# Latent keys and values moved from behind the index queries to behind the latent queries

**Trace summary.** The page is one execution under the profiler, slowest core; times in us unless marked ns, Lnnn a source line. Parts: engine busy times, 40 slices in busy tenths (PEclk is TensorE's granted clock), DMA queues, the critical chain, the costliest instruction groups (busy, mean ns, idle before and its releaser), DMA issues.

```text
span 840.9 us, 15667 instructions
## 1 busy us (share of the span) xinstructions
PE 827.7 (98%) x6316; PEld 771.7 (92%) x6316; DVE 604.7 (72%) x1076; ACT 463.4 (55%) x701; POOL 112.8 (13%) x133
## 2 busy tenths in 40 slices
PE   7999999999999999999999999999999999999996
PEld 6899999999899999988889999998998999999885
DVE  5675788987886877765675568888787687777554
ACT  5666866663446655543447477666535465555440
POOL 1503910006300000000000057000080000000000
PEclk9999999999999999999999999999999999999999
DMA  9959543444579676475847694433457776764731
GB/s 306 241 129 281 175 149 104 148 143 159 156 195 245 189 191 188 156 246 175 268 113 189 128 306 137 151 115 138 151 177 200 190 192 195 201 189 151 249 114 51
DMA packets 190264, 150.98 MB, mean 180 GB/s; under 512 B 32652, under 2 KB 164336, under 8 KB 189936
## 3 DMA queue, kind: packets, MB, share of 16 engines
q1 hardware_dynamic: 181120, 143.09, 57.3%
q10 hardware_dynamic: 9072, 6.90, 3.0%
HBM read 148.63 MB, written 1.06 MB: 178 GB/s over the span
## 4 chain that ended last, share of the span: by engine, by line
PE 95%; DVE 1%; DMA 1%; ACT 1%; SPq 1%; ACTq 1%; issue 0%; DVEq 0%
PE ps L661 29%; PE ps L663 28%; PE ps L662 28%; PE ps L940 3%; PE ps L952 2%; PE ps L971 2%; DMA raw<-w_in 1%; PE ps L719 1%; DVE w_lo L1477 1%; ACTq L1187 1%; ACT w_hi L1138 0%; PE ps L906 0%; PE ps L1037 0%; SPq L623 0%; ACT qm_t L1210 0%
## 5 line engine op out<-in xcount | busy, mean ns | idle before, releaser
L1477 DVE TENSOR_TENSOR w_lo<-raw,w_hi 128x2048 fp32r<-128x2048 f32 (+2 forms) x140 | 302.9, 2165 | 115.4 <-ACT w_hi L1138 115.3
L661 PE MATMUL ps<-xt_hi,w_hi 128*128 128x256 f32 x1232 | 345.4, 280 | 0.2 <-ACT iq_t L1163 0.2
L663 PE MATMUL ps<-xt_hi,w_lo 128*128 128x256 f32 x1232 | 341.0, 277 | 0.0
L662 PE MATMUL ps<-xt_lo,w_hi 128*128 128x256 f32 x1232 | 341.0, 277 | 0.0
L1138 ACT ACTIVATE w_hi<-raw 128x2048 fp32r<-128x2048 f32 (+3 forms) x142 | 252.7, 1784 | 80.6 <-PE ps L663 75.8
L661 PEld LDWEIGHTS ps<-xt_hi,w_hi 128*128 128x128 f32 x1232 | 231.6, 188 | 3.6 <-issue 2.4
L662 PEld LDWEIGHTS ps<-xt_lo,w_hi 128*128 128x128 f32 x1232 | 231.6, 188 | 0.0
L663 PEld LDWEIGHTS ps<-xt_hi,w_lo 128*128 128x128 f32 x1232 | 231.4, 188 | 0.0
L661 PE MATMUL ps<-w_hi,ht_hi 128*128 128x512 f32 x176 | 68.6, 390 | 0.0
L663 PE MATMUL ps<-w_hi,ht_lo 128*128 128x512 f32 x176 | 68.5, 389 | 0.0
L662 PE MATMUL ps<-w_lo,ht_hi 128*128 128x512 f32 x176 | 68.5, 389 | 0.0
(11 more groups left out here) (252 smaller groups left out, 1273.3 us busy)
## 6 DMA issues: line engine op xcount, KB each, us to landing
raw<-ffn_w_up SPq DMA_DIRECT2D x88, 512.0 KB, 5.1
raw<-w_in SPq DMA_DIRECT2D x84, 512.0 KB, 5.7
raw<-ffn_w_down SPq DMA_DIRECT2D x32, 512.0 KB, 4.3
raw<-w_branch SPq DMA_DIRECT2D x24, 512.0 KB, 4.3
raw<-w_out SPq DMA_DIRECT2D x16, 512.0 KB, 4.3
raw<-ffn_w_down SPq DMA_DIRECT2D x24, 256.0 KB, 3.0
decay<-decay_rows ACTq DMA_DIRECT2D x2, 1024.0 KB, 8.8
ln_g<-ln_g ACTq DMA_DIRECT2D x4, 512.0 KB, 3.7
```

Source lines behind the costliest of these rows:

```text
L661: pe.matmul(dst, a_hi, b_hi, start=first, stop=False)
L662: pe.matmul(dst, a_hi, b_lo, start=False, stop=False)
L663: return pe.matmul(dst, a_lo, b_hi, start=False, stop=last)
L1477: ins = dve.tensor_tensor(low, panel_raw(l, p)[0:n, cols], panel_hi(l, p)[0:n, cols].bitcast(F32), ALU.subtract)
```

**Old kernel.**

| what | value |
|---|---|
| time, median of 3 runs | 842.3 us (841.71 to 842.92) |
| the profiled execution's own time | 842.66 us |
| its span in the profile | 840.9 us |
| TensorE (PE) matmul busy | 827.7 us, 98% |
| VectorE (DVE) busy | 604.7 us, 72% |
| ScalarE (ACT) busy | 463.4 us, 55% |
| GpSimd (POOL) busy | 112.8 us, 13% |
| PE's share of the chain that ended last | 95% |
| mean granted TensorE clock | 0.998 |

**Computes.**

```python
z = x @ w_in
c_q, c_kv, k_rope, f_q, f_k, f_v, f_logit, s_q, s_k, s_v, i_q, i_k, i_w, gate_logit = _split_cols(z)
q = (_rmsnorm(c_q, q_norm) @ w_uq)      # latent queries
kv = (_rmsnorm(c_kv, kv_norm) @ w_ukv)  # latent keys and values: 8 heads x (64 + 64)
log_f = jax.nn.log_sigmoid(f_logit + b_forget)
# forgetting attention adds cumsum(log_f) differences to its scores
# sparse attention picks its keys by idx_logit = i_q . i_k
```

**Patch.** The panel of latent keys and values gets number 7 in place of 11, and forget keys, shared keys and index queries move up by one number each. TensorE computes keys and values right behind the latent queries, keys first, into banks 4 and 5, then values into banks 3 and 2; only the second value tile waits for the eviction of the queries' rotary part. The sums of the logarithms share bank 4, so they now wait for the evictions of keys and values (two by ScalarE, two by VectorE). ScalarE's DMA that spreads `decay` is issued after the evictions of the first sparse queries.

```diff
-A_AT, FV_AT, FQ_AT, UQ_AT, FK_AT, KEYS_AT, IQ_AT, UKV_AT, SQ_AT = 0, 2, 4, 6, 7, 9, 10, 11, 12
+A_AT, FV_AT, FQ_AT, UQ_AT, FK_AT, KEYS_AT, IQ_AT, UKV_AT, SQ_AT = 0, 2, 4, 6, 8, 10, 11, 7, 12
-B_VALUES = (2, 3)
+B_VALUES = (3, 2)
+B_NOPE_KEYS = (4, 5)
@@ mla_keys, TensorE
-                pe.wait_ge(s_mla_q_ready, at("mla_q_ready", l, NT))
                 pe.wait_ge(s_weights_lo, at("weights_lo", l, p + 1))
-                for t in range(NT):
-                    tok = slice(P * t, P * t + P)
-                    product(ps[:, B_VALUES[t], :], c_hi[:, 1, tok], c_lo[:, 1, tok], whi[:, 512:1024], wlo[:, 512:1024],
-                            True, True).then_inc(s_mla_kv_product, 1)
                 for j in range(4):
                     cols = slice(P * j, P * j + P)
-                    ins = product(ps[:, B_NOPE[j // 2], T * (j % 2):T * (j % 2) + T], whi[:, cols], wlo[:, cols],
+                    ins = product(ps[:, B_NOPE_KEYS[j // 2], T * (j % 2):T * (j % 2) + T], whi[:, cols], wlo[:, cols],
                                   c_hi[:, 1, :], c_lo[:, 1, :], True, True)
+                ins.then_inc(s_mla_kv_product, 1)
+                for t in range(NT):
+                    if t == 1:
+                        pe.wait_ge(s_mla_q_ready, at("mla_q_ready", l, 1))
+                    tok = slice(P * t, P * t + P)
+                    ins = product(ps[:, B_VALUES[t], :], c_hi[:, 1, tok], c_lo[:, 1, tok], whi[:, 512:1024], wlo[:, 512:1024],
+                                  True, True)
+                    if t == 0:
+                        ins.then_inc(s_mla_kv_product, 1)
                 ins.then_inc(s_panel_used, 1)
@@ decay_sums, TensorE
                 pe.wait_ge(s_log_forgets_ready, at("log_forgets_ready", l, 1))
+                pe.wait_ge(s_mla_kv_even_ready, at("mla_kv_even_ready", l, 2))
+                pe.wait_ge(s_mla_kv_odd_ready, at("mla_kv_odd_ready", l, 2))
@@ order of TensorE
                 mla_queries(l)
+                mla_keys(l)
                 feature_panel(l, FK_AT)
                 decay_sums(l)
                 feature_panel(l, FK_AT + 1)
                 feature_panel(l, KEYS_AT)
                 rope_operands(l)
                 feature_panel(l, IQ_AT)
-                mla_keys(l)
                 feature_panel(l, SQ_AT)
@@ ScalarE
                     if p == SQ_AT:
+                        spread_decay(l)
                         index_relu(l, 0)
...
                     if p == UKV_AT:
                         act.wait_ge(s_mla_kv_product, at("mla_kv_product", l, 1))
+                        act.activation(plain(km_t, 0), plain_psum(0, B_NOPE_KEYS), ACT.Copy).then_inc(s_mla_kv_even_ready, 1)
+                        act.wait_ge(s_mla_kv_product, at("mla_kv_product", l, 2))
                         act.activation(v_tok[:, 0, :], ps[:, B_VALUES[0], :], ACT.Copy).then_inc(s_mla_kv_even_ready, 1)
-                        act.wait_ge(s_panel_used, at("panel_used", l, UKV_AT + 1))
-                        act.activation(plain(km_t, 0), plain_psum(0), ACT.Copy).then_inc(s_mla_kv_even_ready, 1)
-                        spread_decay(l)
@@ VectorE
                     if p == UKV_AT:
-                        dve.wait_ge(s_mla_kv_product, at("mla_kv_product", l, 2))
+                        dve.wait_ge(s_mla_kv_product, at("mla_kv_product", l, 1))
+                        dve.tensor_copy(plain(km_t, 1), plain_psum(1, B_NOPE_KEYS)).then_inc(s_mla_kv_odd_ready, 1)
+                        dve.wait_ge(s_panel_used, at("panel_used", l, p + 1))
                         dve.tensor_copy(v_tok[:, 1, :], ps[:, B_VALUES[1], :]).then_inc(s_mla_kv_odd_ready, 1)
-                        dve.wait_ge(s_panel_used, at("panel_used", l, p + 1))
-                        dve.tensor_copy(plain(km_t, 1), plain_psum(1)).then_inc(s_mla_kv_odd_ready, 1)
```

More of the change, by code:

```diff
@@ L492, in by_head, with plain_psum @@
             return w.rearrange("p (h n) -> p h n", n=n)
-        def plain_psum(a):
-            return ps[HD * a:HD * a + HD, B_NOPE[0]:B_NOPE[1] + 1, :].rearrange("p b (j t) -> p (b j) t", j=2)
+        def plain_psum(a, banks=B_NOPE):
+            return ps[HD * a:HD * a + HD, banks[0]:banks[1] + 1, :].rearrange("p b (j t) -> p (b j) t", j=2)
         def plain(w, a):
```

**Forecast.** TensorE was taken to bound the stage, so only its waits count: 2.6 + 0.9 + 1.5 + 3.0 = 8.0 us a layer, two layers less 0.9 us of removed waits giving +15 us: 857 us, range 848 to 861.

**Effect.** Slower: a run takes 1.4% more time than it did.

The changed kernel takes 854.16 us (median of 4 runs, 852.68 to 854.80) against 842.35 us before: a ratio of 1.0141, 95% interval 1.0129 to 1.0153, slower. Its profiled execution has a span of 852.9 us, 12.0 more than before.

A forecast was written before the change was run, and what follows sets the result against it.

The forecast's parts named there:

- The first term: At the sums of the logarithms, TensorE waits for VectorE's late copies of keys and values: a stall of 2.6 us a layer.
- The follow-on wait on the next forget keys: The next forget keys need a bank that VectorE reads after one more half split: 0.9 us more a layer.
- The second term: Moved products no longer cover ScalarE's late eviction of the index queries: 1 to 2 us, summed as 1.5 a layer.
- The third term: `decay`, spread 5.8 us later, holds VectorE about 5 us before the second pair's maxima; TensorE loses about 3 a layer.

**Why it came out slower, as predicted, by less.**

**The main cause.** The change moved the latent keys and values up in TensorE's program, but left VectorE's and ScalarE's queues (each engine works through its own program in order) such that what TensorE needs next comes late. In the first layer VectorE evicted them at 56.1 to 58.0 us, behind a full split of 2.3 us, for which it first stood idle 3.6, and the rotation of the queries of 2.3; TensorE was done with all that it could do at 55.2. It idled 2.9 us in each layer, and behind that its granted clock was 0.50 for 6.8 us. In sum TensorE idled 6.9 us more (20.1 for 13.2) and was busy 5.1 us longer with the same products (832.8 for 827.7), which is the 12.0 us of the span. With only VectorE's queue reordered, those waits were gone and the ratio fell from 1.0141 to 1.0102, no further because 4.5 us of waits on ScalarE's eviction of the index queries took their place; with ScalarE's DMA copies of keys issued behind the evictions of the rotated parts as well, to 1.0026; with the spread of decay issued earlier too, to 0.9991. So putting three places in two queues right takes back the whole loss. How much belongs to each depends on the order in which they are mended, for each wait hid the next: the spread of decay, mended alone, gave 0.1%, less than the intervals, and as the last of three 0.35%.

The Trainium skill's page "TensorE: Matmul & The Clock Gate" (section "Architectural detail", on engine queue depths) says that ScalarE and VectorE take their instructions in strict order. The trace agrees: the keys, which VectorE takes at 48.4 us in the run where its copies stand first, were evicted at 56.1, behind work that had nothing to do with them.

**The first term, the wait at the sums: right.** 2.6 us a layer were forecast from the length of the split, the rotation and the copies; 2.9 were measured. The forecast end of the copies, 57.9 us, was met at 58.0. The follow-on wait on the next forget keys was put at 0.9 and measured 0.2 in one layer and none in the other, where the sums themselves ran slower; with the spread of decay moved alone, the sums ran at full clock and the wait was 0.7 in each layer. That the bank shared between keys and sums is not what matters was shown by giving the sums another bank: the wait moved one step on and grew to 3.8 us, and the time stayed (853.2 us).

**Missed: the clock.** The prediction added up waits at full clock, as if products always took the same time. In the profiled execution the clock was at half for 13.7 us in these stages, and the same products took 5.1 us longer over the span. The Trainium skill's page "TensorE: Matmul & The Clock Gate" (Part 1) says that a gate passes half or all of the clock's pulses by how busy the engine has lately been; the trace agrees, with 1.00 before the idle stretch and 0.50 behind it. By that rule an idle stretch of TensorE has a second price behind it, and that belonged in the sum. What it adds at the end is not isolated, though: between the executions of the changed kernel with a mean clock of 0.990 and of 0.995 the time differs by only 2.0 us, where 0.005 of an 853 us span is 4.3; and with part of the idle stretch filled the profiled execution had 6.8 us at half clock in place of 13.7, yet the median was 854.8 us, no less than the 854.2 without it.

**The second term, the eviction of the index queries: real, but hidden.** 1 to 2 us a layer were forecast, none was seen: ScalarE evicted the first of them at 76.2 us in the first layer and TensorE finished the second only near 77.0. The forecast priced this wait as if the one at the sums did not stand in front of it, but that wait and the slow clock held TensorE back more than ScalarE: with the idle stretch filled and the clock at full in the first layer, TensorE waited only 0.3 us here, and with VectorE's queue mended 2.1 and 2.4 us. (The 69.7 us of the forecast is the end of the first of the two evictions before the change; the second ended at 70.0.)

**The third term, the late decay: mis-sized, and the step of the sum that failed.** 3 us a layer were forecast; the changed kernel loses none in the first layer and 1.3 us in the second. The forecast had VectorE stand 5 us in front of the selection; it stood 1.5 and 2.1. It carried the later issue of the spread, 5.8 us, through to the selection in full, as if the way there kept its length; but the DMA took 6.4 us where it had taken 8.8, and GpSimd's two masks 2.2 where they had taken 4.2. With the two other places mended, decay cost more: spreading it earlier took the ratio from 1.0026 to 0.9991, about 3 us for both layers.

**The sum.** 15 us were forecast (857 us) and 11.8 measured (854.16), inside the range of 848 to 861 us. The closeness is partly luck: the second and third terms, forecast at 9.0 us (1.5 and 3.0 in each of two layers), came to 1.3, and a term that was not forecast brought 5.1.

**Still open.** Whether a longer filling of the idle stretch would have kept the clock up in the second layer wasn't tried. With about half of the stretch filled the first layer won 2.5 us and the second gave them back. So how much of the loss would be left with the waits as they are and the clock at full is not known. Why the DMA and GpSimd's mask were quicker in the changed kernel is open too, and so is whether it is the store of the sums that holds ScalarE's next DMA issue.

**What to carry to other kernels.**

When work moves up in the busiest engine's program, move its evictions up in the other engines' queues too, and go through every in-order queue for what now stands in front of them: the panel split that changed size, the DMA issue that blocks. A wait that the profile shows may hide the next one of the same size, so a repair is judged by running it, not by the wait that it removes. An idle stretch of the matmul engine can have a slower clock behind it, so count both, and expect part of the second price to be covered by later waits.

**What the runs showed of the hardware that was not expected.**

- An idle stretch of 2.9 us was followed by the lower clock for 6.8 us in both layers of the changed kernel, but for 3.4 us in both layers of the kernel that differs from it only in when decay is spread. That need not be a property of the two kernels: the changed kernel's executions had mean clocks of 0.990 to 0.995, the other's 0.989 to 0.993. With VectorE's evictions first, a stretch of 2.4 us was followed by 3.4 us at half clock in the second layer and one of 2.1 us by none in the first; with the filling, one of 2.2 us in the attention stage was not quite over when a fall of 3.4 us began. Idle stretches of 1.3 and 0.7 us behind a filling of 1.7 us left the clock up in one layer and not in the other.
- GpSimd's mask of 128 x 1024 values took 3.14 us before and 1.09 us in the changed kernel, and 3.14 us again in the kernel with all three places mended; in each it was the second of two masks of the same size, the first of which always took 1.1 us.
- ScalarE's issue of a 64 KB DMA (row of 2.8 to 4.4 us) ended 13.1 to 14.2 us behind the issue of the store of the sums, in both layers of four kernels with different times of that store; before the change the store took 13.2 us from issue to landing. It is 4 KB an issue, written in pieces of one value by its access pattern. In the changed kernel, where the first of the two key copies was issued 12.5 and 11.8 us behind the store, the row of the second took 0.6 us.
